# The residual of a hybrid decoder trunk kept with channels on partitions

## What was changed

x is held with channels on partitions, eight blocks of 128 channels by 256 tokens; it comes in and goes out in that layout, which the host lays out. The out-products now hold the weights and move the hidden values, so a block of output has x's layout. One VectorE pass per block computes x + gate * product, the gate being a column. ScalarE squares each block; TensorE sums the columns against a vector of ones, and after root and reciprocal spreads 1/rms into a PSUM bank that VectorE reads directly. There are no turns of x, no gate rows and no gate turns. c arrives as one row and is spread over the partitions by TensorE. The host packs each weight slot so that one DMA brings it, and all small vectors as one array of columns, which replaces 13 row loads and two turns. Most constants and the positions load later, and the rotary angles are computed after the first hidden layer.

```diff
@@ TensorE
-            def row_slot(s, banks, first, last_, rows, l, o):
-                def products(k, t, nh):
-                    ts = slice(t * P, (t + 1) * P)
-                    cols = slice(k * D + nh * 512, k * D + nh * 512 + 512)
-                    rh, rl = rows(k)
-                    return ((rh[:, ts], wh[:, s % 2, cols]), (rh[:, ts], wl[:, s % 2, cols]),
-                            (rl[:, ts], wh[:, s % 2, cols]))
...
+            def out_slot(n, s, first, last_, rows, l, o):
+                def product(k, c, start, stop):
+                    w0 = k * D + c * P
+                    return mm3(out_block(n, c), (s % 2, slice(w0, w0 + P)), *rows(k), start, stop)
                 if last_:
                     split_ready(s, 1, o, l)
+                    for c in range(KD):
+                        product(0, c, False, False)
+                        ins = product(1, c, False, True)
+                        if c in (1, 3, 5, 6):
+                            ins.then_inc(*one("out_done"))
+                    ins.then_inc(*one("w_used"))
                     return
                 for k in range(2):
                     split_ready(s, k, o, l)
+                    for c in range(KD):
+                        ins = product(k, c, first and k == 0 and c in (0, 2, 4, 6, 7), False)
                 ins.then_inc(*one("w_used"))
...
-            def turn_x(l, n):
-                for g in range(4):
-                    pe.wait_ge(*(at("x_last", 3 * n + g, l) if g else at("x_ready", n + 1, l)))
-                    for c in range(g % 2 * 4, g % 2 * 4 + 4):
-                        nc.tensor.transpose(turned(c)[:, g // 2 * P:(g // 2 + 1) * P],
-                                            x[:, g // 2, c * P:(c + 1) * P], ident)
...
+            def norm(l, n, inc=one):
+                for c in range(KD):
+                    pe.wait_ge(*at("sq_ready", (n - 1) * KD + c + 1, l))
+                    for t in range(TT):
+                        ins = M(PS[:, SUM_BANK, t:t + 1], scr[:, c, t * P:(t + 1) * P], onecol,
+                                start=(c == 0 and t == 0), stop=(c == KD - 1), skip_group_check=True)
+                ins.then_inc(*inc("ss_done"))
+                pe.wait_ge(*at("rinv_ready", n, l))
                 for t in range(TT):
-                    ins = M(rms_bank(n)[:, t * P:(t + 1) * P], stat[:, 8 + t:9 + t].broadcast_to([P, P]), ident,
-                            start=True, stop=True)
+                    ins = nc.tensor.transpose(PS[:, RMS_BANK, t * P:(t + 1) * P],
+                                              stat[:, 2 + t:3 + t].broadcast_to([P, P]), ident)
                 ins.then_inc(*inc("rb_done"))
-            def gate_sum(gr, l):
-                pe.wait_ge(*at("ada_used", 4 * gr + 4, l))
-                for i in range(4):
-                    col = ADA_COL[gr] + i
-                    ins = nc.tensor.transpose(PS[:, GATE_ROW_BANK[gr], i * P:(i + 1) * P],
-                                              adac[:, col:col + 1].broadcast_to([P, P]), ident)
-                ins.then_inc(*one("gate_cols"))
...
+            for nh in range(2):
+                ins = M(bank(6 + nh), cst[0:1, P:2 * P], crow[0:1, nh * 512:(nh + 1) * 512], start=True, stop=True)
@@ ScalarE
             def norm_stats(l, n, inc=one):
                 nc.scalar.activation(warm[:, :], one_b[:, :], ACT.Sqrt)
-                for g in range(4):
-                    act.wait_ge(*(at("x_last", 3 * n + g, l) if g else at("x_ready", n + 1, l)))
-                    nc.scalar.activation(scr_part(g), part(g), ACT.Square, accum_out=stat[:, g:g + 1])
...
+                for c in range(KD):
+                    if n:
+                        act.wait_ge(*at("x_ready", (n - 1) * KD + c + 1, l))
+                    nc.scalar.activation(scr[:, c, :], x[:, c, :], ACT.Square).then_inc(*inc("sq_ready"))
+                act.wait_ge(*at("ss_done", n, l))
+                nc.scalar.activation(stat[:, 0:2], PS[:, SUM_BANK, 0:2], ACT.Sqrt, scale=1.0 / D,
+                                     bias=epsb[:, 0:1]).then_inc(*inc("rt_ready"))
@@ VectorE
-            def norm_row(l, n):
-                dve.wait_ge(*at("rb_done", n + 1, l))
-                V.tensor_copy(rms, rms_bank(n))
-                dve.drain()
...
             def evac_out(l, n, s, ls):
-                for g in range(4):
...
-                    ins = V.scalar_tensor_tensor(scr_part(g), bank(OUT_BANKS[n][g]), (0.5, 1.0, 0.5)[n],
-                                                 gb[:, (g % 2) * 512:(g % 2 + 1) * 512], ALU.mult, ALU.mult)
...
-                    dve.drain()
-                    V.tensor_tensor(part(g), part(g), scr_part(g), ALU.add).then_inc(*one("x_last"))
+                if ls < DEPTH:
+                    split_half(s, 0, still, ls)
+                for c in range(KD):
...
+                    gc = n * KD + c
+                    V.scalar_tensor_tensor(x[:, c, :], out_block(n, c), gatec[:, gc:gc + 1], x[:, c, :],
+                                           ALU.mult, ALU.add).then_inc(*one("x_ready"))
                 if ls < DEPTH:
                     split_half(s, 1, still, ls)
@@ SyncE
-                for half in (1, 0):
-                    c0 = half * F + j * P
-                    sp.dma_start(halves(s)[:, half], win[f][:, l * KD:(l + 1) * KD, c0:c0 + P])\
-                        .then_inc(sem(f"raw_loaded{s % 4}"), 16)
+                whole(s, win[f][:, l * KF + j, :])
...
-            sp.dma_start(crow[:, :], a["c"].broadcast_to([P, D])).then_inc(sem("c_loaded"), 16)
-            sp.dma_start(cst[:, 0:P], a["consts"][:, 0:P]).then_inc(sem("id_loaded"), 16)
+            sp.dma_start(cst[:, 0:2 * P], a["consts"][:, 0:2 * P]).then_inc(sem("id_loaded"), 16)
+            sp.dma_start(crow[0:1, :], a["c"]).then_inc(sem("c_loaded"), 16)
```

More of the change, by code:

```diff
@@ L57 @@
 SLOTS = 100
+MIX_SLOTS = BRANCH - ATT_IN
 IN_COLS = {
@@ L326, in hybrid_trunk, with out_block @@
         mt = v3(at_("merge_t", 4 * T), 4)
-        posi = at_("pos_i", T, I32, off=0)
+        posi = at_("pos_i", T, I32, off=names["hf"] + 8 * T)
         ang = at_("ang", 4 * T)[:, :].rearrange("p (a b) -> p a b", a=4)
         PS = ctx.enter_context(nc.psum_tensor("PS", [P, 8, 512], F32))
[L332 to L345, removed]
+        def out_block(n, c):
+            if c == KD - 1:
+                return PS[:, LAST_BANK[n], 0:T]
+            return PS[:, 4 + c // 2, (c % 2) * T:(c % 2 + 1) * T]
+        rms = PS[:, RMS_BANK, 0:T]
         def bank(b):
@@ L417, in _ @@
         def _(sp):
-            win = [a[n].rearrange("l (k p) n -> p (l k) n", p=P) for n in ("ffn1_w_in", "ffn2_w_in")]
+            win = [a[n].rearrange("l s p n -> p (l s) n") for n in ("ffn1_w_in", "ffn2_w_in")]
             wout = [a[n].rearrange("l (k p) n -> p (l k) n", p=P) for n in ("ffn1_w_out", "ffn2_w_out")]
-            wmix = a["mix_w_in"].rearrange("l (k p) n -> p (l k) n", p=P)
+            wmix = a["mix_w_in"].rearrange("l s p n -> p (l s) n")
             wbr = a["branch_w"].rearrange("l n (k p) d -> p (l n k) d", p=P)
@@ L460, in ffn_loads @@
                         ada((14, 59)[f] + j, o, l)
[L461 to L471, removed]
+                    if l == 0 and f == 0 and j == 6:
+                        sp.dma_start(cst[:, 2 * P:N_CST], a["consts"][:, 2 * P:N_CST]).then_inc(sem("cst_loaded"), 16)
+                        sp.dma_start(posi[NOPE:P, :], a["positions"].broadcast_to([P - NOPE, T]))\
+                            .then_inc(sem("pos_loaded"), 16)
+                    if l + 1 < DEPTH and f == 1 and j == 6:
+                        sp.wait_ge(*at("mod_done", 1, l))
+                        sp.dma_start(vec[:, :], a["vectors"][l + 1]).then_inc(sem("vec_loaded"), 16)
                 for s, o in steps(sp, s1, 11, peel=1, tail=2):
@@ L512, in small_loads @@
                     .then_inc(sem("small_loaded"), 16)
[L514 to L535, removed]
@@ L557, in _ @@
                     free(s, still, l)
[L558 to L571, removed]
-                        c0 = ONE_BLOCK[s]
-                        sp.dma_start(raw[:, s % 4, 0:D].rearrange("p (k n) -> p k n", k=KD),
-                                     wmix[:, kd, c0:c0 + P]).then_inc(inc, 16)
[L575 to L578, removed]
+                    whole(s, wmix[:, l * MIX_SLOTS + s - ATT_IN, :])
                     if s < RW_IN:
@@ L583, in _ @@
                     free(s, still, l)
-                    for half in range(2):
-                        c0 = GATE0 + j * 256 + half * P
-                        sp.dma_start(halves(s)[:, half], wmix[:, l * KD:(l + 1) * KD, c0:c0 + P])\
-                            .then_inc(sem(f"raw_loaded{s % 4}"), 16)
-                    if j == 8:
-                        gate_row(l, 1)
+                    whole(s, wmix[:, l * MIX_SLOTS + s - ATT_IN, :])
                     for n in ADA_LOADS.get(j, ()):
@@ L671, in ffn @@
                         round_w(s + 2, o, l)
```

(215 more changed lines are left out.)

157 lines of the change are left out of this document (37 added, 120 removed).

## What the kernel has to compute

```python
c_act = silu(c)                                   # one row of 1024
for l in range(2):
    mod = (c_act @ ada_w[l] + ada_b[l]).reshape(1, 3, 3, 1024)     # shift, scale, gate for each sub-layer
    h = rms_norm(x, norm_g[l, 0]) * (1 + mod[:, 0, 1]) + mod[:, 0, 0]
    x = x + 0.5 * mod[:, 0, 2] * swiglu(h, ffn1_w_in[l], ffn1_w_out[l])      # inner width 2816
    h = ...                                                        # the same with norm_g[l, 1], mod[:, 1]
    x = x + mod[:, 1, 2] * token_mixer(h, ...)    # RWKV-7 | stick-breaking | latent attention, merged, @ mix_w_out
    h = ...                                                        # norm_g[l, 2], mod[:, 2]
    x = x + 0.5 * mod[:, 2, 2] * swiglu(h, ffn2_w_in[l], ffn2_w_out[l])
return rms_norm(x, final_norm_g)
```

## Baseline

| what | value |
|---|---|
| median time of 3 runs | 1408.91 us |
| time of the profiled execution, and its span | 1413.88 us, 1412.1 us |
| TensorE matmul busy (PE) | 1319.6 us, 93% of the span |
| VectorE busy (DVE) | 947.3 us, 67% |
| ScalarE busy (ACT) | 641.2 us, 45% |
| GpSimd busy (POOL) | 237.3 us, 17% |
| mean granted TensorE clock | 0.975 of full speed |
| chain that ended last, by engine | PE 82%, DVE 8%, DMA 4%, ACT 3% |
| read from HBM | 299.73 MB |

### Profiler output for the unedited kernel

The page is one execution under the profiler, slowest core; times in us unless marked ns, Lnnn a source line. Parts: engine busy times, 40 slices in busy tenths (PEclk is TensorE's granted clock), DMA queues, the critical chain, the costliest instruction groups (busy, mean ns, idle before and its releaser), DMA issues.

```text
span 1412.1 us, 27823 instructions
## 1 busy us (share of the span) xinstructions
PE 1319.6 (93%) x11744; PEld 1228.1 (87%) x11744; DVE 947.3 (67%) x1321; ACT 641.2 (45%) x939; POOL 237.3 (17%) x250
## 2 busy tenths in 40 slices
PE   1799998999999998999989999999999999899997
PEld 1799987978799988999879998798878998899986
DVE  4766658667655776666676766776765478666756
ACT  2443335475633435444354443448563343544433
POOL 3333300011020001332003331100103000023300
PEclk7899999999999999999999999999999999999999
DMA  9999876926303966998669997873550195599862
GB/s 333 311 310 282 294 263 184 269 60 179 91 4 106 312 178 196 268 287 279 240 206 297 292 310 265 264 194 90 147 164 7 41 306 192 177 274 286 291 215 97
DMA packets 333862, 302.23 MB, mean 214 GB/s; under 512 B 19896, under 2 KB 295489, under 8 KB 333761
## 3 DMA queue, kind: packets, MB, share of 16 engines
q1 hardware_dynamic: 333760, 300.82, 69.1%
HBM read 299.73 MB, written 1.05 MB: 213 GB/s over the span
## 4 chain that ended last, share of the span: by engine, by line
PE 82%; DVE 8%; DMA 4%; ACT 3%; DVEq 1%; issue 1%; SPq 1%; ACTq 0%
PE PS L1542 18%; PE PS L1490 17%; PE PS L1492 17%; PE PS L1491 17%; PE PS L1916 3%; DVE wl L944 2%; DMA ada_w_ring<-in_ada_w 2%; DMA raw<-in_mix_w_in 2%; DVE ada_w_ring L1023 1%; DVE x L993 1%; PE PS L1734 1%; PE PS L1532 1%; DVEq L992 1%; DVE scr L974 1%; PE PS L1552 1%
## 5 line engine op out<-in xcount | busy, mean ns | idle before, releaser
L944 DVE TENSOR_TENSOR wl<-raw,wh 128x1024 fp32r<-128x1024 f32 (+1 forms) x400 | 468.6, 1212 | 299.1 <-ACT wh L612 298.9
L1490 PE MATMUL PS<-h_hi,wh 128*128 128x256 f32 x2128 | 602.7, 283 | 33.0 <-DVE h_lo L968 27.0
L612 ACT ACTIVATE wh<-raw 128x1024 fp32r<-128x1024 f32 (+1 forms) x400 | 397.0, 1039 | 508.3 <-PE PS L1492 312.6
L1491 PE MATMUL PS<-h_lo,wh 128*128 128x256 f32 x2128 | 596.9, 281 | 0.0
L1492 PE MATMUL PS<-h_hi,wl 128*128 128x256 f32 x2128 | 596.6, 280 | 0.0
L1490 PEld LDWEIGHTS PS<-h_hi,wh 128*128 128x128 f32 x2128 | 408.1, 192 | 38.8 <-issue 34.1
L1491 PEld LDWEIGHTS PS<-h_lo,wh 128*128 128x128 f32 x2128 | 406.8, 191 | 0.2
L1492 PEld LDWEIGHTS PS<-h_hi,wl 128*128 128x128 f32 x2128 | 406.0, 191 | 0.0
L1023 DVE SCALAR_TENSOR_TENSOR ada_w_ring<-ada_w_ring,c_row 128x1024 f32<-128x1024 f32 x160 | 195.5, 1226 | 17.3 <-DMA ada_w_ring<-in_ada_w 16.9
L1403 POOL CAST hid_hi<-hf 128x256 fp32r<-128x256 f32 x88 | 97.1, 1103 | 366.2 <-DVE hf L1005 366.2
L1542 PE MATMUL PS<-wh,hid_hi 128*128 128x512 f32 x320 | 99.8, 393 | 0.0
(11 more groups left out here) (302 smaller groups left out, 1434.3 us busy)
## 6 DMA issues: line engine op xcount, KB each, us to landing
raw<-in_ffn_w_in SPq DMA_DIRECT2D x176, 512.0 KB, 5.5
ada_w_ring<-in_ada_w SPq DMA_DIRECT2D x160, 512.0 KB, 5.8
raw<-in_mix_w_in SPq DMA_DIRECT2D x90, 512.0 KB, 6.1
raw<-in_ffn_w_out SPq DMA_DIRECT2D x44, 1024.0 KB, 5.8
raw<-in_branch_w SPq DMA_DIRECT2D x8, 1024.0 KB, 9.3
raw<-in_mix_w_out SPq DMA_DIRECT2D x8, 1024.0 KB, 4.9
gate_row<-in_ada_b SPq DMA_DIRECT2D x6, 512.0 KB, 6.6
raw<-in_mix_w_in SPq DMA_DIRECT2D x2, 1024.0 KB, 6.2
```

The source lines that it names most:

```text
L612: nc.scalar.activation(wh[:, s % 2, h * n:(h + 1) * n], raw[:, s % 4, h * n:(h + 1) * n], ACT.Copy).then_inc(*one("w_hi"))
L944: V.tensor_tensor(wl[:, s % 2, h * n:(h + 1) * n], raw[:, s % 4, h * n:(h + 1) * n], wh[:, s % 2, h * n:(h + 1) * n].bitcast(F32), ALU.sub ...
L1490: M(out, wh[(slice(None),) + wsl], rhs_h, start=start, stop=False, skip_group_check=True)
L1491: M(out, wh[(slice(None),) + wsl], rhs_l, start=False, stop=False, skip_group_check=True)
```

## Measured

Change in run time: -0.67%.

The changed kernel took 1402.68 us (median of 12 runs, 1391.75 to 1417.77) against 1412.8 us for the kernel before (12 runs): a ratio of 0.9933, 95% interval 0.9909 to 0.9958. One run of the changed kernel, over 1.5% above its fastest, is left out of the ratio. The ratio is a gain of some 9.5 us (5.9 to 12.9), half of what was forecast, and the time lies above the range given.

What follows compares the result with a forecast made beforehand. The prediction took PE to set the time over most of the span, with the change acting at the seams. Savings of 8 us (seams), 5 (gate turns), 4 and perhaps 1 (start) and 2 (tail) gave 20, so 1389 us, range 1376 to 1400.

Steps and rivals of the forecast that it cites:

- the step: At seams of two sub-layers: ScalarE's squares end last, perhaps 1.2 us earlier; 1.5 us saved a seam, about 8 for five.
- Weight loads: In out-products holding weights: if loads showed, 10 ns each would add 25 us, giving 1414 us; slower by over 1%: 0.06.
- Out-products cost the same per column: In out-products: holding weights and moving 256 columns means twice the instructions at half the time, 112 against 223 ns each.
- The gate turns, 5 us: In out-products: the gate turns go; eight took 0.87 us on the chain, four to each of twelve, so 5 us saved.
- The start, 5 us: Before the first in-product, fed by DMA: 1.3 MB less saves 4 us; a copy and small loads perhaps 1 more.
- The tail, 2 us less: At the kernel's end, from 1401.19 to 1412.1: about 2 us of evacuation is saved.
- Packed slots bring nothing: In weight loading: packed slots relieve DMA where PE doesn't wait for it, so they save nothing.

## Looking back

### Where the prediction failed, and where it held

- **The main cause.** The kernel gained about 9.5 us, not 20, because the norm's new column sums take back what the seams and the tail should have given. With seven of eight blocks' sums left out, the kernel took 1385.57 us beside 1399.13 for the changed kernel on the same chip, 13.6 us less. By the traces of two such pairs the sums cost 2.0 to 2.6 us at each of five seams and 2 us at the end, 13.6 and 12.8 us in all. The forecast of 1389 us and 13.6 us would be about 1402 us, where it was measured; that it fits so closely is luck, as other terms missed by some us both ways and the median before was 1408.91 us for the forecast and 1412.8 in the comparison.
- **Where the step failed.** The prediction took ScalarE's squares for what ends last at a seam and counted 1.5 us less a seam, 8 us for five. The squares did end earlier, by 2.0 us at the first seam where it said 1.2: 1.25 us after the start of the last out-product, from 3.24. But it gave no price to the 32 passes of TensorE that sum the squared columns. They follow the out-products in TensorE's order and took 4.16 us at the first seam; the root began 3.07 us after the last square. With one block's sums alone the five seams together took 23.8 us, so without most of the passes the saving would have been more than the 8 us forecast. A pass moves one column and costs as much as a product of 256: at the end of the kernel 3.63 us for 32 is 113 ns, the pace of the in-products. With all sums done twice the kernel took 1438.4 us, 1.0227 of the time of the kernel before. The five seams were 35.5 us before and 35.3 us after.
- **Weight loads.** The prediction saw the danger of weight loads that show, but in the wrong place. With 256 moving columns they don't show: 528 out-products took 59.7 us where 264 of 512 columns, with two sets of gate turns, had taken 61.1. With one moving column they do: the 32 loads fill 4.19 us at the first seam, as long as the passes. That the load sets a pass's 113 ns is read from this and was not tested with another size of weights. The Trainium skill, "TensorE: Matmul & The Clock Gate", section "LDWEIGHTS (loading the stationary operand)", gives a load's time by the columns of the weights; an estimate for 128 columns by its formula is 107 ns. The trace, at 113 ns a pass at the full clock, is some 6% above it; at the low clock, with the sums done twice, a pass took about 210 ns, double the estimate, and there the measurement decides.
- **Out-products cost the same per column.** Nearly: 113.3 ns from start to start for 256 columns is 226.6 for 512, before 228.9. Over 1248 products that is 2.9 us of gain not forecast. The 112 and 223 ns of the prediction are too low, as its windows of 35 us also count products over their edges, and the second also four gate turns.
- **The gate turns, 5 us.** Right: the six out-stages are 8.1 us shorter. Of that, 2.9 is the pace and 0.4 a longer pace at the start of the first one before, which leaves 4.8.
- **The start, 5 us.** It is 5.7 us shorter, but the bytes were not the whole of it. With c as 128 copies and the constants back at the start, the first in-product came at 41.81 us, against 39.14 with the change and 44.82 before. So 2.7 us came by the bytes, where 4 were counted; the other 3 came by what else changed at the start, packed slots, packed vectors and the order of loads, which no run takes apart.
- **The tail, 2 us less.** Wrong by its sign: 2.6 us longer. The sums stand there too, worth 2 us, and the output now also waits for 1/rms to be spread and for eight passes of scaling, 3.22 us, instead of four, 2.74 us.
- **Packed slots bring nothing.** Right for the stages: packets fell from 333862 to 65137 and the DMA share from about 0.97 to 0.82 at like GB/s, and the three later in-stages got 1.1 us shorter together.

### What to carry to other kernels

Price every operation that a change adds on the path, above all small ones: here a pass with a single moving column took 113 ns, as long as one with 256, and a reduction over partitions that makes the data the weights needed 32 of them for a norm. When a link of a chain is shortened, ask what ends last behind it: here the squares ended 2 us earlier and the sums took their place. Measure an expected gain of one per cent by stretches of the trace as well as by the span, and compare kernels side by side on the same chip.

### What was not expected of the hardware

At the same granted clock of 1.00, products of 256 columns run either 113.3 or 117.8 ns apart, for stretches of up to 185 us, with nothing else between them (311 or 312 against 299 or 300 in 35 us). In seven traces, from some 730 to 2650 products were at the longer pace, times 4.5 ns 3 to 12 us of a run. In the trace before there were about 2350 and in the first of the changed kernel 775, which makes 7.1 us of the 17.5 us between the spans. That leaves 10.4 us, inside the interval of the timed runs (5.9 to 12.9). Changes of pace come often, not always, with a change of the granted clock; what sets it stays open. A stretch with the same code varies in other ways too: the mixers took 531.0 us in the second trace of the changed kernel and 537.7 in its first, and no run here tells why.

With the sums twice, the granted clock fell from 1.00 to the low level (1.2 GHz) while TensorE went through nothing but one-column passes with their weight loads, 64 of them in 10.33 us, and a pass then cost about double. In the changed kernel the window of the sums has 0.85, and the first 5.8 us of products behind them 0.50.
